# Attention's value product turned round: transposed probabilities stationary, V moving in plain 32-bit

## The chip, the cores and the metric

One core of a Trainium2 chip runs the whole program. The metric is device time in microseconds (us) of one execution, here the median of several. The engines of a core work from queues of their own and wait for each other by semaphores: TensorE (PE in the rows, its weight loads PEld), VectorE (DVE), ScalarE (ACT), GpSimd (POOL) and SyncE (SP), which only issues transfers here.

## What is computed

Two encoder layers over 1024 prompt rows and 256 sample rows, model width 1024. Of a layer, the attention of eight heads matters here; each head has 96 columns of queries and keys and 64 of values. Prompt and sample attend each to itself:

```python
def block(args):                      # 128 queries at a time
    qn_b, qr_b = args
    s = (jnp.einsum('bqhd,bkhd->bhqk', qn_b, k_nope)
         + jnp.einsum('bqhd,bkd->bhqk', qr_b, k_rope))
    p = jax.nn.softmax(s.astype(jnp.float32) * scale, axis=-1)
    return jnp.einsum('bhqk,bkhd->bqhd', p.astype(val.dtype), val)
```

Around it stand input projections, a spatial gating product, the output projection and a gated feed-forward product. Each layer's six modulation rows are a product of the condition with `w_mod`; most of them are computed during the first layer's attention.

## The kernel before

Rows lie in ten tiles of 128: eight of the prompt, two of the sample. A product to be exact in 32 bits is made of three in the one-pass format F32R: each operand is split in a high part and a low part (`product`, lines 595 to 597). GpSimd splits all weights (lines 580 and 582), ScalarE and VectorE split activations.

Attention is a pipeline of 80 units a layer (`STEPS`): eight heads of ten units, a unit being one tile of 128 queries. Units 0 to 7 of a head have eight key tiles, units 8 and 9 (the sample's) two. The order on each engine is written out in a loop over steps n. On TensorE a step has `scores` of unit n (six products of 512 columns, into one of two pairs of PSUM banks), `transpose_probs` of unit n-1 (eight transposes into banks 4 and 5) and half of `values` of an earlier pair of units. Between, `prep` transposes two tiles of the next head's queries or keys into bank 7, ten times a head. VectorE takes the row maximum (line 1536), ScalarE the exponential (1131).

The value product stands V as the stationary operand, its high and low part side by side as 128 columns, and moves the transposed probabilities of two units, 256 columns, once their low part and once their high part (lines 744 and 745). So the probabilities too are split: ScalarE writes the high part (1148), VectorE the low part (1547). V is split likewise (`v_hi`, `v_lo`). The product comes out with queries as columns; ScalarE copies it (1156), TensorE transposes it back in bank 7 (`transpose_values`, 759), ScalarE scales the low half (1166) and VectorE adds the high half, scaled by the inverted row sum, into the rows (1562).

In the first layer 40 modulation products run in the steps too (`modulation`, 774): 16 products into the columns 256 to 511 of bank 6, whose first half holds the value product. ScalarE copies one part (1107), VectorE adds the bias and the other part (1574, 1576), and counts `s_mrow`, which the next value product waits for. `MOD_WITHIN` and `MOD_END` place five of them in eight steps from step 5 on. GpSimd splits their weights two chunks ahead; the same two halves of the weight buffer take `w_out` next, each after the last modulation product that reads it.

At the end of attention SP loads the gated rows (`sgu_d`) into the space that probabilities and V held, after all `w_out` pieces. The merged rows are squared (1173), normed (1615, 1624), transposed (606) and multiplied by `w_out`.

Of the kernel before, what the change touches and what calls it, by code (L numbers as in the profile page):

```python
# [18 lines left out]
F32 = mybir.dt.float32  # L19
F32R = mybir.dt.float32r  # L20
# [4 lines left out]
P = 128  # L25
# [8 lines left out]
def trunk_program(nc, a, y_prompt, y_sample):  # L34
# [41 lines left out]
    with ctx:  # L76
# [19 lines left out]
        o_low = sb("o_low", [P, 2, VD])  # L96
# [40 lines left out]
        v_raw = att[:, 3968:3968 + NT * VD].rearrange("p (t c) -> p t c", c=VD)  # L137
        ot_buf = [att[:, 4608 + 256 * i:4864 + 256 * i] for i in range(2)]
# [6 lines left out]
        def pT(b): return [f[:, 4 * TOK + 2048 * b:4 * TOK + 2048 * (b + 1)].rearrange("p (k q) -> p k q", q=256) for f in hf]  # L145
        def v_prm(par): return hf[par][:, 4 * TOK + 4096:4 * TOK + 5120].rearrange("p (t c) -> p t c", c=P)
# [187 lines left out]
        PTB = [-(-BLKS[b][1] // 4) for b, _ in UNITS]  # L334
        NPT = sum(PTB)
# [7 lines left out]
        V_PROMPT_AT, V_SAMPLE_AT = 8, 4  # L343
# [6 lines left out]
        MOD_WITHIN, MOD_END = {}, {}  # L350
        for n in range(5, NS + 4):
            if len(MOD_WITHIN) + len(MOD_END) < NLH:
                if n % 2:
                    MOD_WITHIN[n] = len(MOD_WITHIN) + len(MOD_END)
                elif n % 8 == 0:
                    MOD_END[n] = len(MOD_WITHIN) + len(MOD_END)
        assert len(MOD_WITHIN) + len(MOD_END) == NLH
# [10 lines left out]

        def o_place(i): return 256 + i * P
# [49 lines left out]
        s_hv = sem("v_loaded")  # L419
# [3 lines left out]
        s_vh = sem("v_hi")  # L423
        s_vl = sem("v_lo")
# [3 lines left out]
        s_pt = sem("probs_transposed")  # L428
        s_pth = sem("probs_hi")
        s_ptl = sem("probs_lo")  # L430
        s_pv = sem("values_ready")
        s_ot = sem("values_copied")
        s_tr = sem("values_transposed")
        s_ri = sem("sums_inverted")
        s_oh = sem("low_half_scaled")
# [20 lines left out]
        DPP = 2 * HT_  # L456

# [15 lines left out]
        def _(sp):  # L473
# [38 lines left out]
            for l in range(L):  # L512
# [73 lines left out]
        def _(pe):  # L586
# [36 lines left out]
            for l in range(L):  # L623
# [56 lines left out]
                transposed = [l * H * NPREP, l * H * NBLK]  # L680

                def prep(h, i):
# [9 lines left out]
                    if h or i >= 8:  # L692
                        pe.wait_ge(s_htl, transposed[0])
                        if transposed[1]:
                            pe.wait_ge(s_od, transposed[1])
# [20 lines left out]
                def transpose_probs(h, s):  # L716
                    u = (l * H + h) * NU + s
                    pe.wait_ge(s_exp, u + 1)
                    n = (l * H + h) * NPT + sum(PTB[:s])
                    nk = BLKS[UNITS[s][0]][1]  # L720
                    before = PTB[s - 1] if s else PTB[-1]
                    for c in range(PTB[s]):
                        if n:
# [1020 lines left out]
```

## Time and profile before

| | |
|---|---|
| median of 3 runs | 3696.1 us (3693.67 to 3696.79) |
| profiled execution | 3700.85 us |
| its span, first to last instruction | 3699.0 us |
| TensorE busy in the span | 3358.4 us (91%) |
| VectorE, ScalarE, GpSimd busy | 1582.8, 1031.7, 1395.8 us |
| TensorE clock granted, mean | 0.958 |

Busy time of TensorE is modelled from pipelined instructions, so a busy TensorE is not one at its peak. How fast equal records follow each other is read from their starts in the timeline. A share over the whole span mixes stages with different limits, so stretches are cut out of it.

### The profile page before, as it was taken

What the parts mean: (1) busy time and instruction counts of PE and PEld (TensorE: products, weight loads), DVE (VectorE), ACT (ScalarE), POOL (GpSimd) and SP (SyncE); (2) the same over time, 40 slices, a digit from 0 to 9 for tenths busy, and PEclk for the clock granted to TensorE, in tenths of its full rate; (3) what the DMA queues carried; (4) which work ended last, traced back from release to release, by engine and by line L of the source; (5) the groups of instructions that cost most, each with busy time, mean ns of one, the idle gap of its engine ahead of it and who ended that gap; (6) DMA issues with size and microseconds to landing.
All of it is one profiled execution on the core that took longest, in us unless ns stands there. A gap on an engine that the chain in (4) does not pass through costs nothing. (4 is left out here: it accounts for less than half of the span.)

```text
span 3699.0 us, 48829 instructions
## 1 busy us (share of the span) xinstructions
PE 3358.4 (91%) x19532; PEld 3024.3 (82%) x19532; DVE 1582.8 (43%) x2807; ACT 1031.7 (28%) x2298; POOL 1395.8 (38%) x804
## 2 busy tenths in 40 slices
PE   5997888879899999999998978887989999999996
PEld 1987677767799998889988867776779999899996
DVE  3115677774333333533233146877333333352223
ACT  2323454563300101211004234776330010121001
POOL 2210577740454444545540302000045444455441
PEclk7998899989999999999999989998999999999998
DMA  6204544433322223322223134111232222233221
GB/s 206 70 21 145 150 137 132 155 101 86 115 79 75 75 69 84 113 83 75 80 65 104 58 116 133 27 37 61 75 114 79 76 75 69 83 123 92 80 75 63
DMA packets 397728, 337.90 MB, mean 91 GB/s; under 512 B 107192, under 2 KB 325000, under 8 KB 397504
## 3 DMA queue, kind: packets, MB, share of 16 engines
q1 hardware_dynamic: 249808, 233.18, 20.6%
q10 hardware_dynamic: 147696, 101.61, 9.4%
q8 instruction: 156, 2.56, 0.3%
q14 instruction: 68, 0.56, 0.0%
HBM read 282.87 MB, written 51.87 MB: 90 GB/s over the span
## 5 line engine op out<-in xcount | busy, mean ns | idle before, releaser
L580 POOL TENSOR_SCALAR w_hi<-raw 128x1024 fp32r<-128x1024 f32 (+2 forms) x400 | 436.8, 1092 | 2194.4 <-PE ps L597 2045.4
L582 POOL TENSOR_TENSOR w_lo<-raw,w_hi 128x1024 fp32r<-128x1024 f32 (+2 forms) x400 | 966.7, 2417 | 33.3
L595 PE MATMUL ps<-ht_lo,w_hi 128*128 128x320 f32 x2816 | 874.1, 310 | 5.2 <-DVE ht_lo L1358 3.2
L596 PE MATMUL ps<-ht_hi,w_lo 128*128 128x320 f32 x2816 | 872.2, 310 | 0.0
L597 PE MATMUL ps<-ht_hi,w_hi 128*128 128x320 f32 x2816 | 872.2, 310 | 0.0
L595 PE MATMUL ps<-w_lo,ht_hi 128*128 128x512 f32 (+2 forms) x2040 | 783.8, 384 | 59.4 <-DVE ht_lo L1358 24.3
L596 PE MATMUL ps<-w_hi,ht_lo 128*128 128x512 f32 (+2 forms) x2040 | 777.5, 381 | 0.0
L597 PE MATMUL ps<-w_hi,ht_hi 128*128 128x512 f32 (+2 forms) x2040 | 775.6, 380 | 0.0
L595 PEld LDWEIGHTS ps<-ht_lo,w_hi 128*128 128x128 f32 x2816 | 530.6, 188 | 8.1 <-DVE ht_lo L1358 3.9
L596 PEld LDWEIGHTS ps<-ht_hi,w_lo 128*128 128x128 f32 x2816 | 530.7, 188 | 1.6
L597 PEld LDWEIGHTS ps<-ht_hi,w_hi 128*128 128x128 f32 x2816 | 530.5, 188 | 0.0
L595 PEld LDWEIGHTS ps<-w_lo,ht_hi 128*128 128x128 f32 x2040 | 392.0, 192 | 129.9 <-DVE ht_lo L1358 25.9
L1667 DVE TENSOR_TENSOR ps<-ps,stage 128x320 f32<-128x320 f32 x176 | 87.5, 499 | 908.2 <-PE ps L597 899.6
L597 PEld LDWEIGHTS ps<-w_hi,ht_hi 128*128 128x128 f32 x2040 | 391.8, 192 | 65.0
L596 PEld LDWEIGHTS ps<-w_hi,ht_lo 128*128 128x128 f32 x2040 | 391.9, 192 | 61.5
L1683 DVE TENSOR_TENSOR tokm<-ps,tokm 128x512 f32<-128x512 f32 x400 | 275.8, 690 | 246.0 <-PE ps L597 246.0
L1271 ACT ACTIVATE stage<-ps 128x320 f32<-128x320 f32 x176 | 75.7, 437 | 924.5 <-PE ps L597 907.5
L1278 ACT ACTIVATE ht_hi<-ps 128x320 fp32r<-128x320 f32 x176 | 76.9, 438 | 555.5 <-DVE ps L1667 555.5
L606 PE MATMUL ps<-ident,tokm 128*128 128x128 f32 x580 | 106.7, 320 | 101.2 <-ACT tbank L935 47.5
L1547 DVE TENSOR_TENSOR ht_lo<-ps,ht_hi 128x512 fp32r<-128x512 f32 (+1 forms) x288 | 177.9, 653 | 35.5 <-ACT ht_hi L1148 34.6
L1536 DVE TENSOR_REDUCE stat<-ps 128x1 f32<-128x1024 f32 (+1 forms) x160 | 168.9, 1056 | 50.5 <-PE ps L597 50.0
L606 PEld LDWEIGHTS ps<-ident,tokm 128*128 128x128 f32 x580 | 79.0, 162 | 126.2 <-issue 37.1
(127 smaller groups left out, 3710.7 us busy)
## 6 DMA issues: line engine op xcount, KB each, us to landing
raw<-in_w_gate_dram SPq DMA_DIRECT2D x88, 512.0 KB, 3.8
raw<-in_w_up_dram SPq DMA_DIRECT2D x88, 512.0 KB, 3.8
raw<-in_w_down_dram SPq DMA_DIRECT2D x88, 512.0 KB, 3.5
raw<-in_w_mod_dram SPq DMA_DIRECT2D x80, 512.0 KB, 4.1
x_rows<-tokm ACTq DMA_DIRECT2D x30, 512.0 KB, 5.0
x_old<-x_rows ACTq DMA_DIRECT2D x30, 512.0 KB, 4.3
kv_rows<-stage ACTq DMA_DIRECT2D x20, 512.0 KB, 3.3
tokm<-kv_rows ACTq DMA_DIRECT2D x30, 320.0 KB, 4.1
```

Of the source, the lines that this page charges most:

```text
L580: pool.tensor_scalar(hi, r, 1.0, 0.0, ALU.mult, ALU.add).then_inc(s_whi, 1)
L582: pool.tensor_tensor(lo, r, hi.bitcast(F32), ALU.subtract).then_inc(s_w, 1)
L595: pe.matmul(out, lhs[0], rhs[1], start=first, stop=False)
L596: pe.matmul(out, lhs[1], rhs[0], start=False, stop=False)
L597: return pe.matmul(out, lhs[0], rhs[0], start=False, stop=last)
L606: ins = pe.transpose(ps[:, b, i * P:(i + 1) * P], src, ident[:, :])
L1271: act.activation(stage[:, c * 320:(c + 1) * 320], ps[:, c, 0:320], ACT.Silu).then_inc(s_sil, 1)
L1278: act.activation(act_ring(half, j % 4)[0][:, c * 320:(c + 1) * 320], ps[:, 2 + c, 0:320], ACT.Copy).then_inc(s_ah, 1)
L1536: link(dve.tensor_reduce(c, psf[:, (u % 2) * 1024:(u % 2) * 1024 + w], AX.X, ALU.max))
L1547: dve.tensor_tensor(lo, ps[:, 4 + c, 0:w * P].rearrange("p (k q) -> p k q", q=P), hi.bitcast(F32), ALU.subtract).then_inc(s_ptl, 1)
L1667: dve.tensor_tensor(up, up, stage[:, c * 320:(c + 1) * 320], ALU.mult).then_inc(s_a32, 1)
L1683: dve.tensor_tensor(f, ps[:, 4 + n % 2, :], f, ALU.add).then_inc(s_acc, 1)
```

## The change

Each unit is now multiplied alone. `values(h, s)` puts the transposed probabilities of one unit and one key tile, 128 by 128, as the stationary operand, and moves V's 64 columns, both as plain 32-bit numbers; eight such products (two for a sample unit) gather in bank 6 with queries as rows. Nothing of probabilities or V is split any more. `transpose_probs` fills bank 4 for ScalarE and bank 5 for VectorE, and each copies its four tiles (`probs_copy`). `attention_rows` inverts the row sum and scales the product straight into the rows. So V's split, the copy and the transposes of the result and the scaled low half are gone, and the pipeline is two steps shorter at its end. V's rows are double-buffered (`v_odd`), and the transposed probabilities lie in `gate_row` and `x_old`, which are free during attention.

The modulation products stand at the end of every odd step from 1 to 79 (`MOD_AT`). VectorE's two adds for them now both read PSUM: the first writes its sum back there. At the end, SP loads six tiles of gated rows after the last even head's values, and the other four after the last copies of probabilities have been transposed.

```diff
-        v_smp = sb("v_smp", [P, TS, P], F32R)
+        v_odd = sb("v_odd", [P, NT, VD])
...
-        v_raw = att[:, 3968:3968 + NT * VD].rearrange("p (t c) -> p t c", c=VD)
-        ot_buf = [att[:, 4608 + 256 * i:4864 + 256 * i] for i in range(2)]
+        v_rows = [att[:, 3968:3968 + NT * VD].rearrange("p (t c) -> p t c", c=VD), v_odd[:, :, :]]
+
+        pT = [x.rearrange("p (k q) -> p k q", q=P) for x in (gate_row[:, :], x_old[:, :, :].rearrange("p h c -> p (h c)"))]
...
+        PT_ACT = [s < 2 * NBLK - 1 for s in range(NU)]
+        PT_DVE = [s != 2 * NBLK - 2 for s in range(NU)]
...
+        MOD_AT = {2 * i + 1: i for i in range(NLH)}
...
-                sp.wait_ge(s_vl, 2 * H * (l + 1))
+                sp.wait_ge(s_pv, unit_no(l, H - 1, 0))
                 for t in range(4, NT - 1):
                     sp.dma_start(tokm[:, 1, t, :], sgu_d[t]).then_inc(s_sld[0], 16)
-
-                sp.wait_ge(s_pt, NPT * H * (l + 1))
+                sp.dma_start(tokm[:, 1, NT - 1, :], sgu_d[NT - 1]).then_inc(s_sld[2], 16)
+
+                sp.wait_ge(s_pta, act_copies(l + 1, 0, 0))
+                sp.wait_ge(s_ptd, dve_copies(l + 1, 0, 0))
                 for t in range(4):
                     sp.dma_start(tokm[:, 1, t, :], sgu_d[t]).then_inc(s_sld[1], 16)
-
-                sp.wait_ge(s_tr, NBLK * H * (l + 1))
-                sp.dma_start(tokm[:, 1, NT - 1, :], sgu_d[NT - 1]).then_inc(s_sld[2], 16)
...
-                            pe.wait_ge(s_ptl, n - before + 1 if c == 0 and before == 2 else n)
-                        for j in range(min(4, nk)):
-                            ins = pe.transpose(ps[:, 4 + c, j * P:(j + 1) * P], p_buf[u % 2][:, (4 * c + j) * P:(4 * c + j + 1) * P], ident[:, :])
-                        ins.then_inc(s_pt, 1)
-
-                def values(h, b, part):
...
-                    for k in range(part * nk // 2, (part + 1) * nk // 2):
-                        pe.matmul(ps[:, 6, 0:256], v[:, k, :], lo[:, k, :], start=k == 0, stop=False)
-                        ins = pe.matmul(ps[:, 6, 0:256], v[:, k, :], hi[:, k, :], start=False, stop=k == nk - 1)
-                    if part:
-                        ins.then_inc(s_pv, 1)
+                    w = min(4, BLKS[UNITS[s][0]][1])
+
+                    def four(bank, k0):
+                        for j in range(w):
+                            ins = pe.transpose(ps[:, bank, j * P:(j + 1) * P], p_buf[u % 2][:, (k0 + j) * P:(k0 + j + 1) * P], ident[:, :])
+                        return ins
+
+                    if PT_ACT[s]:
+                        if act_copies(l, h, s):
+                            pe.wait_ge(s_pca, act_copies(l, h, s))
+                        four(4, 0).then_inc(s_pta, 1)
+                    if PT_DVE[s]:
+                        if dve_copies(l, h, s):
...
+                        four(5, 4 if PT_ACT[s] else 0).then_inc(s_ptd, 1)
+
+                def values(h, s):
+
+                    k0, nk, _ = BLKS[UNITS[s][0]]
+                    u = unit_no(l, h, s)
+                    pe.wait_ge(s_pca, act_copies(l, h, s + 1))
+                    pe.wait_ge(s_pcd, dve_copies(l, h, s + 1))
+                    if s == 0:
+                        pe.wait_ge(s_hv[h % 2], 16 * (l * H // 2 + h // 2 + 1))
+                    if u:
+                        pe.wait_ge(s_od, u)
+                    if modulated[0]:
+                        pe.wait_ge(s_mrow, modulated[0])
+                    for k in range(nk):
+                        ins = pe.matmul(ps[:, 6, 0:VD], pT[u % 2][:, k, :], v_rows[h % 2][:, k0 + k, :], start=k == 0, stop=k == nk - 1)
+                    ins.then_inc(s_pv, 1)
...
-                def transpose_values(h, b):
...
-                    pe.wait_ge(s_ot, blocks)
+                    if units:
+                        pe.wait_ge(s_od, units)
...
-                for n in range(NS + 4):
+                for n in range(NS + 2):
                     if n < NS:
                         scores(*STEPS[n])
-                    if n >= 4 and n % 2 == 0 and n < NS + 3:
-                        values(STEPS[n - 4][0], STEPS[n - 4][1] // 2, 1)
+                    if n >= 2:
+                        values(*STEPS[n - 2])
...
-                    if n >= 3 and n % 2 and n < NS + 3:
-                        values(STEPS[n - 3][0], STEPS[n - 3][1] // 2, 0)
...
-                    if l == 0 and n in MOD_END:
-                        modulation(MOD_END[n], (n - 2) // 2)
+                    if l == 0 and n in MOD_AT:
+                        modulation(MOD_AT[n], n - 1)
...
+                def probs_copy(h, s):
+                    if PT_ACT[s]:
+                        u = unit_no(l, h, s)
+                        w = min(4, BLKS[UNITS[s][0]][1])
+                        if u >= 2:
+                            act.wait_ge(s_pv, u - 1)
+                        act.wait_ge(s_pta, act_copies(l, h, s + 1))
+                        act.activation(pT[u % 2][:, 0:w, :], ps[:, 4, 0:w * P].rearrange("p (k q) -> p k q", q=P), ACT.Copy).then_inc(s_pca, 1)
...
-                attention_squares(NBLK * H - 2)
...
-                    for c in range(PTB[s]):
-                        dve.wait_ge(s_pth, (l * H + h) * NPT + sum(PTB[:s]) + c + 1)
-                        w = min(4, nk)
-                        hi, lo = (x[:, 4 * c:4 * c + w, (s % 2) * P:(s % 2 + 1) * P] for x in pT(n % 2))
-                        dve.tensor_tensor(lo, ps[:, 4 + c, 0:w * P].rearrange("p (k q) -> p k q", q=P), hi.bitcast(F32), ALU.subtract).then_inc(s_ptl, 1)
...
+                        dve.tensor_copy(pT[u % 2][:, k0:k0 + w, :], ps[:, 5, 0:w * P].rearrange("p (k q) -> p k q", q=P)).then_inc(s_pcd, 1)
+
+                def attention_rows(h, s):
+
+                    u = unit_no(l, h, s)
+                    b, i = UNITS[s]
+                    c = stat[:, 4 + u % 4:5 + u % 4]
+                    dve.wait_ge(s_exp, u + 1)
+                    link(dve.reciprocal(c, c))
+                    dve.wait_ge(s_pv, u + 1)
+                    dve.tensor_scalar(tokm[:, 0, BLKS[b][2] + i, h * VD:(h + 1) * VD], ps[:, 6, 0:VD], c, None, ALU.mult).then_inc(s_od, 1)
...
-                    link(dve.tensor_tensor(rows, ps[0:2, 6, 256:512], tbank[0:2, c % 2, i % 2 * 256:(i % 2 + 1) * 256], ALU.add))
                     dve.wait_ge(s_ml, i + 1)
-                    dve.tensor_tensor(rows, rows, stage[0:2, HB + i % 2 * 256:HB + (i % 2 + 1) * 256], ALU.add).then_inc(s_mrow, 1)
+                    prod = ps[0:2, 6, 256:512]
+                    link(dve.tensor_tensor(prod, prod, tbank[0:2, c % 2, i % 2 * 256:(i % 2 + 1) * 256], ALU.add))
+                    dve.tensor_tensor(rows, prod, stage[0:2, HB + i % 2 * 256:HB + (i % 2 + 1) * 256], ALU.add).then_inc(s_mrow, 1)
...
+                    if n >= 2:
+                        attention_rows(*STEPS[n - 2])
...
-                    if l == 0 and n in MOD_END:
-                        modulation_rows(MOD_END[n])
+                    if l == 0 and n in MOD_AT:
+                        modulation_rows(MOD_AT[n])
```

TensorE, second layer, a step at an odd number in the kernel before, from the last of the scores: 759 transposes the value product back, 726 the probabilities, 744 and 745 multiply, 698 prepares the next head.

```order
L597 MATMUL ps<-ht_hi 128x512
L759 MATMUL ps<-ident,tokm 128x128 x2
L726 MATMUL ps<-ident,tokm 128x128 x8
L744 MATMUL ps<-ht_lo,ht_hi 128x256
L745 MATMUL ps<-ht_hi 128x256
...
L698 MATMUL ps<-ident,tokm 96x128 x2
```

The kernel after, the same place, 591 the last of the scores, 740 the value product, 715 the probabilities, 690 preparation:

```order
L591 MATMUL ps<-ht_hi 128x512
L740 MATMUL ps<-v_odd,gate_row 128x64 x8
L690 MATMUL ps<-ident,tokm 96x128 x2
L715 MATMUL ps<-ident,tokm 128x128 x8
```

The value product moved ahead of the transposes, eight instructions a unit, and the transposes of its result are gone.

VectorE, first layer, from one modulation's two adds (1574, 1576) through the next unit's row maximum (1536) in the kernel before; 1547 is the low part of the probabilities, 1562 the rows of the result:

```order
L1574 TENSOR_TENSOR stage<-ps,tbank 2x256
L1576 TENSOR_TENSOR stage<-stage 2x256
L1562 SCALAR_TENSOR_TENSOR tokm<-ps,stat,o_low 128x64 x2
L1547 TENSOR_TENSOR ht_lo<-ps,ht_hi 128x4x128 x2
L1524 TENSOR_TENSOR ht_lo<-ps,ht_hi 96x256
L1536 TENSOR_REDUCE stat<-ps 128x1
L1537 TENSOR_SCALAR stat<-stat 128x1
L1547 TENSOR_TENSOR ht_lo<-ps,ht_hi 128x4x128 x2
```

The kernel after, up to the two adds (1494, 1495) and the next maximum (1461); 1480 and 1482 are sums inverted and rows scaled, 1472 the copy of probabilities, 1454 preparation:

```order
L1461 TENSOR_REDUCE stat<-ps 128x1
L1462 TENSOR_SCALAR stat<-stat 128x1
L1480 RECIPROCAL stat<-stat 128x1
L1482 TENSOR_SCALAR tokm<-ps,stat 128x64
L1472 COPY gate_row<-ps 128x512
L1454 TENSOR_TENSOR ht_lo<-ps,ht_hi 96x256
L1494 TENSOR_TENSOR ps<-ps,tbank 2x256
L1495 TENSOR_TENSOR stage<-ps,stage 2x256
L1461 TENSOR_REDUCE stat<-ps 128x1
L1462 TENSOR_SCALAR stat<-stat 128x1
L1480 RECIPROCAL stat<-stat 128x1
```

The adds moved to the end of the step, and of them the second reads PSUM; the copy stands once for the two subtractions.

SP, the end of the first layer's attention, before:

```order
L509 DMA raw<-in_w_mod_dram 128x2x512 x4
L509 DMA raw<-in_w_out_dram 128x2x512 x8
L530 DMA tokm<-sgu_rows 128x512 x5
L534 DMA tokm<-sgu_rows 128x512 x4
L537 DMA tokm<-sgu_rows 128x512
L509 DMA raw<-in_w_gate_dram 128x8x128
```

and after:

```order
L504 DMA raw<-in_w_mod_dram 128x2x512 x4
L504 DMA raw<-in_w_out_dram 128x2x512 x8
L525 DMA tokm<-sgu_rows 128x512 x5
L526 DMA tokm<-sgu_rows 128x512
L531 DMA tokm<-sgu_rows 128x512 x4
L504 DMA raw<-in_w_gate_dram 128x8x128
```

The single tile moved ahead of the four; all of them still stand behind the eight pieces of `w_out`.

## Rows read from the trace of the kernel before

**Rows 1.** Stretch table, second layer, one head: engines busy (instructions), clock, DMA share, GB/s.

```profile
2374.00:2411.00 37.00, 32.20 (x221) 28.08 (x221) 29.68 (x66) 26.35 (x65) 0.00 (x0) 1.00 0.13 32
```

**Rows 2.** Line 1536, row maxima in each layer's attention: durations in ns, first and last start.

```profile
L1536 DVE TENSOR_REDUCE stat<-ps x80: 403/1213/1226, 397.1 to 809.5; 128x1 f32<-128x1024 f32 x64, 128x1 f32<-128x256 f32 x16
...
L1536 DVE TENSOR_REDUCE stat<-ps x80: 405/1210/1225, 2264.2 to 2560.9; 128x1 f32<-128x1024 f32 x64, 128x1 f32<-128x256 f32 x16
```

**Rows 3.** Waits in the second layer's attention, then the first's: us, times, longest.

```profile
PE ps L759 <- DVE ht_lo L1524: 28.9, 27, 1.5
...
PE ps L744 <- DVE stage L1576: 38.2, 27, 3.3
```

**Rows 4.** Timeline, TensorE, second layer: start us, us, engine, line, operation, count.

```profile
2404.75 0.39 PE L596 MATMUL ps<-ht_hi,ht_lo 96*128 96x512 f32 x1
...
2405.91 0.28 PE L744 MATMUL ps<-ht_lo 128*128 128x256 f32 x1
...
2406.87 0.38 PE L698 MATMUL ps<-ident,tokm 128*96 128x128 f32 x2
...
2407.09 1.04 PE L726 MATMUL ps<-ident,tokm 128*128 128x128 f32 x8
```

**Rows 5.** Stretch table for line 620 alone, plain 32-bit products: TensorE, loads, clock.

```profile
38.00:46.00 8.00, 8.00 (x19) 1.45 (x17) 1.00 0.00 1
```

**Rows 6.** Timeline, TensorE, first layer: spatial gating products of 128 moving columns.

```profile
301.59 0.27 PE L595 MATMUL ps<-ht_lo,ht_hi 128*128 128x128 f32 x1
301.70 0.28 PE L596 MATMUL ps<-ht_hi,ht_lo 128*128 128x128 f32 x1
```

**Rows 7.** Groups by line, second layer's attention, weight loads: busy us, mean ns, idle before.

```profile
L726 PEld LDWEIGHTS ps<-ident,tokm 128*128 128x128 f32 x544 | 62.6, 143 | 6.8 <-ACT tokm L1131 6.1 <-issue 0.4
...
L744 PEld LDWEIGHTS ps<-ht_lo 128*128 128x128 f32 x128 | 24.3, 190 | 0.5
```

**Rows 8.** Groups by line, second layer's attention, VectorE and ScalarE.

```profile
L1547 DVE TENSOR_TENSOR ht_lo<-ps,ht_hi 128x512 fp32r<-128x512 f32 x128 | 82.3, 685 | 12.3 <-ACT ht_hi L1148 11.6
...
L1131 ACT ACTIVATE tokm<-ps,stat 128x1024 f32<-128x1024 f32 x64 | 71.7, 1120 | 0.8 <-DVE stat L1537 0.8
L1148 ACT ACTIVATE ht_hi<-ps 128x512 fp32r<-128x512 f32 x128 | 69.6, 597 | 9.8 <-PE ps L726 9.0
...
L1524 DVE TENSOR_TENSOR ht_lo<-ps,ht_hi 96x256 fp32r<-96x256 f32 x72 | 30.2, 419 | 31.5 <-ACT ht_hi L1090 30.6
...
L1562 DVE SCALAR_TENSOR_TENSOR tokm<-ps,stat,o_low 128x64 f32<-128x64 f32 x80 | 18.7, 276 | 2.9 <-ACT o_low L1166 2.9
...
L1537 DVE TENSOR_SCALAR stat<-stat 128x1 f32<-128x1 f32 x80 | 12.3, 154 | 2.8
```

**Rows 9.** Timeline, first layer, a modulation product and what follows it.

```profile
476.64 0.28 PE L774 MATMUL ps<-w_lo,cs_split 128*34 128x256 f32 x1
...
478.51 0.38 PE L759 MATMUL ps<-ident,tokm 128*128 128x128 f32 x2
...
479.13 2.35 POOL L582 TENSOR_TENSOR w_lo<-raw,w_hi 128x1024 fp32r<-128x1024 f32 x1
...
479.86 1.89 DVE L1576 TENSOR_TENSOR stage<-stage 2x256 f32<-2x256 f32 x1
```

**Rows 10.** Timeline at the ends of the first and second attention, and DMA issues there.

```profile
809.49 0.40 DVE L1536 TENSOR_REDUCE stat<-ps 128x1 f32<-128x256 f32 x1
...
811.78 1.74 SPq L534 DMA_DIRECT2D tokm<-sgu_rows  x4
...
833.20 0.80 PE L595 MATMUL ps<-w_lo,ht_hi 128*128 128x512 f32 x1 [1.56 <-DVE ht_lo L1369]
...
2560.94 0.41 DVE L1536 TENSOR_REDUCE stat<-ps 128x1 f32<-128x256 f32 x1
...
2573.24 1.97 PE L606 MATMUL ps<-ident,tokm 128*128 128x128 f32 x8 [5.78 <-DVE tokm L1615]
...
tokm<-sgu_rows SPq DMA_DIRECT2D x5, 256.0 KB, 3.3
```

More of the change, by code:

```diff
@@ L333, in trunk_program @@
         NU = len(UNITS)
-        PTB = [-(-BLKS[b][1] // 4) for b, _ in UNITS]
-        NPT = sum(PTB)
+        PT_ACT = [s < 2 * NBLK - 1 for s in range(NU)]
+        PT_DVE = [s != 2 * NBLK - 2 for s in range(NU)]
+        NPA, NPD = sum(PT_ACT), sum(PT_DVE)
         STEPS = [(h, s) for h in range(H) for s in range(NU)]
@@ L342, in trunk_program @@
         PREP_LATE = {1: 0, 2: 1, 3: 2, 4: 4, 5: 5, 6: 7, 7: 8, 8: 9}
-        V_PROMPT_AT, V_SAMPLE_AT = 8, 4
+        QK_AT, V_AT = 8, 4
         def piece(i):
             return (i // 4, i % 4) if i < 8 else (i - 8, 4)
[L350 to L357, printed above, removed]
+        MOD_AT = {2 * i + 1: i for i in range(NLH)}
+        assert max(MOD_AT) < NS
         def prep_at(n, where):
@@ L418, in trunk_program @@
         s_hl = sem("head_loaded")
-        s_hv = sem("v_loaded")
+        s_hv = [sem(f"v_loaded{i}") for i in range(2)]
         s_prep = sem("head_transposed")
@@ L456, in trunk_program, with unit_no, act_copies, dve_copies @@
         DPP = 2 * HT_
+        def unit_no(l, h, s): return (l * H + h) * NU + s
+        def act_copies(l, h, s):
+            return (l * H + h) * NPA + sum(PT_ACT[:s])
+        def dve_copies(l, h, s): return (l * H + h) * NPD + sum(PT_DVE[:s])
         def after_product(eng, key):
@@ L762, in modulation @@
-                def modulation(i, blocks):
+                    w = min(4, BLKS[UNITS[s][0]][1])
[7 more added lines that the diff above has]
+                        four(4, 0).then_inc(s_pta, 1)
@@ L764, in modulation @@
+                modulated = [0]
+                def modulation(i, units):
                     c, part = divmod(i, 2)
                     pe.wait_ge(s_css, 1)
-                    pe.wait_ge(s_ot, blocks)
+                    if units:
+                        pe.wait_ge(s_od, units)
                     if i:
@@ L1132, in exponentials @@
                                    scale=SCALE, accum_out=stat[:, 4 + u % 4:5 + u % 4]).then_inc(s_exp, 1)
-                def pt_done(u):
-                    hh, s = divmod(u, NU)
-                    return hh * NPT + sum(PTB[:s + 1])
-                def probs_hi(h, s):
-                    n = ((l * H + h) * NU + s) // 2
-                    u = (l * H + h) * NU + s
-                    nk = BLKS[UNITS[s][0]][1]
-                    if n >= 2 and s % 2 == 0:
-                        act.wait_ge(s_pv, n - 1)
-                    for c in range(PTB[s]):
-                        act.wait_ge(s_pt, pt_done(u) - PTB[s] + c + 1)
-                        w = min(4, nk)
-                        act.activation(pT(n % 2)[0][:, 4 * c:4 * c + w, (s % 2) * P:(s % 2 + 1) * P],
-                                       ps[:, 4 + c, 0:w * P].rearrange("p (k q) -> p k q", q=P), ACT.Copy).then_inc(s_pth, 1)
@@ L1177, in _ @@
                 load_first(TP, NT, s_first_sample)
[L1178 to L1179 removed]
+                for h in range(2):
+                    load_v(h)
+                for n in range(NS + 2):
                     if prep_at(n, PREP_EARLY):
                         prep_hi(*prep_at(n, PREP_EARLY))
[L1182 to L1189 removed]
+                    if n % 2 == 0 and n >= 4 and STEPS[n - 4][0] == H - 1:
+                        attention_squares((n - 4) // 2)
                     if 1 <= n <= NS:
[L1191 removed]
+                        probs_copy(*STEPS[n - 1])
                     if n < NS:
```

172 lines of the change are left out of this document (32 added, 140 removed).

## The prediction, made before the changed kernel had run

> **What bounds the kernel now.** I read the stretch table first, because only the two attention stretches differ between the kernels. In a regular head of the second layer, which repeats every 37.0 us, TensorE is busy 32.2, VectorE 29.7 and ScalarE 26.4, at a granted clock of 1.00 [rows 1]. So no engine is full, and a cycle of waits sets the period. The row maxima, one per unit, give the length of each stretch: 412.4 us in the first layer and 296.7 in the second [rows 2]. The difference, 115.7, is what the 40 modulation products cost: 2.9 each.
>
> The waits say where the cycles close. In the second layer TensorE loses 28.9 us ahead of line 759, the transposes of the result, which share bank 7 with preparation and wait until VectorE has read it (1524). In the first it loses 38.2 us ahead of the value product, behind VectorE's last modulation add [rows 3]. That add has little to do, yet it took 1.89 us beside a GpSimd split of 2.35 us that began ahead of it and ended after it [rows 9]. The add works from SBUF to SBUF, like the split.
>
> **TensorE's own work, a head.** Busy times overlap, so I count spacings. Five score records lie between 2404.75 and 2405.91: .23 each. Eight value records of 256 columns lie between 2405.91 and 2406.87: .12. The pair of line 698 takes .22. Eight transposes take 1.04, less .17 that the last record hangs over: .87, or .109 each [rows 4]. Before, a head has 48 long score records (11.0), six short at half that (.7), 68 transposes (7.4), 20 of preparation (2.2), 68 value records (8.1) and ten transposes of the result (1.1): 30.5 of 37.0 us. Waits are the other 6.5.
>
> After, all but the last two terms stay: 21.3. The value product is new. A unit of the prompt has eight products of 64 columns, a sample unit two: 68 a head. How a plain 32-bit product is carried out shows at line 620: 19 records in 8.00 us of full TensorE, at clock 1.00 [rows 5], .42 each for 512 columns where a score record takes .23. There are two records to an instruction, and each takes two column times. So a head has 136 records, and 64 columns flow through in .42/512 x 64 = .053 us. But each record also needs a fresh load of 128 columns, so I expect the load to set the pace.
>
> **The price of a record** is the step on which everything hangs, because each .01 us of it makes 136 x 16 x .01 = 21.8 us. No row of before has a plain 32-bit load of 128 columns followed by so short a product. The nearest is the one-pass product of 128 columns, each with a new load: .11 apart, 301.59 to 301.70 [rows 6], though the same columns inside 512 would flow in .06. So there the load already sets the pace. I take .111. Loads of such operands are shown with 190 ns, those of transposes with 143 [rows 7]. Low end: if the load were hidden wholly, the columns and a start cost would remain, some .064 (half a 128-column spacing of .11, plus .009). High end: if a 32-bit load runs twice as long, .21. I take .111, as its row has the same number of columns in the load and a load for each record.
>
> The Trainium skill ("TensorE: Matmul & The Clock Gate", on LDWEIGHTS) gives a load as its columns over 1.2 GHz, 107 ns for 128; the row says .11. By its figure the sum would be some 9 us lower. The skill also ("FP8 and Floating Point Precision", "TensorE Precision Notes") has true FP32 as four passes through the array, and two records of two column times agree with it [rows 5]; by passes alone a product would take the time of the first rival below.
>
> **The head after.** Value records: 136 x .111 = 15.1, so TensorE's work is 36.4 a head. For a full step it is 1.38 + 1.78 + .87 + .22 = 4.25. VectorE's step holds the maximum 1.21, its negation .15, one copy .69, rows .28, inversion .15 and preparation .42: 2.9. ScalarE's holds 1.12 with its sum .21, one copy .60 and preparation .38: 2.3 [rows 8]. So TensorE becomes the bound, with 1.3 us to spare in each step. The removed splits of probabilities, results and V on VectorE and ScalarE save nothing directly; they only make this slack.
>
> Which waits remain? The value product of unit n-2 now follows the scores of n, 1.38 us that cover a copy of .69. Beside units 8 and 9 the scores last only .7 or .35, so the products of units 7 and 9 stand behind VectorE's copy and a preceding maximum, by .7 and .6; two preparations that come early wait .2 each. That makes 1.7 a head. The wait at 759 is gone with its instruction, and what is late next is TensorE itself. V's rows arrive a head ahead (double buffer): cover over 30 us against a transfer of some 3; without it, about 4 us a head. Head: 36.4 + 1.7 = 38.1, against 37.0: +1.1, or **+19 us** over 16 heads (first layer alike).
>
> **Modulation.** Sixteen records take 476.64 to 478.51, 1.87 us [rows 9]; 39 of the 40 lie within the stretch of maxima: 72.9. After each product come scores of 1.38 and then a value product that waits for VectorE's adds. Both adds now read PSUM; the one that did before (1574) is not among the rows that GpSimd held, and I put each at .41, as the smallest maximum over the same port [rows 2]. ScalarE's copy, then two adds, against 1.38: .15 exposed, in 31 of them. In the eight that precede short scores, 1.2. Sum 72.9 + 4.7 + 9.6 = 87.2, against 115.7: **-28.5 us**.
>
> **Ends.** In the second layer 12.3 us pass from the last maximum to the transposes of merged rows, 2560.94 to 2573.24 [rows 10]. There the pipeline is two steps shorter and the result is not turned back: I take off 3.6 (a step of sample scores, transposes and copy, some 1.8, twice). In the first layer, 23.7 us pass from 809.49 to 833.20. The last modulation product now stands at step 79, the very end. It frees the last half of the weight buffer, so on SP and GpSimd a `w_out` split of some 3.5 us and its piece follow, and SP's ten tiles of gated rows stand behind that (four issues took 1.74, .435 each; landing 3.3). Product 4.2 + split 3.5 + pieces .45 + 4.35 + landing 3.3 = 15.8, then squares and norm 1.7 and the transposes and splits before the first product 9.7: 27.2, **+3.5**. Together -.1.
>
> **Sum.** 19 - 28.5 - .1 = -9 or so, rounding included. The profiled execution, 3700.85, was 4.75 above the median of 3696.1; 3700.85 - 9 = 3692, which stands to the median as **3687**. With +-.005 on the record (11 us) and +-10 on the modulation's exposure, the forecast's own range is 3672 to 3704.
>
> **Rivals.**
> 1. *Short loads*: records at .064. For it: columns alone need .053, and transposes' loads are shorter. Against: [rows 6] has the load as the pace. TensorE's work falls by 6.4 a head to 30.0, less than a head took before, and some of the 6.5 of waits comes back; half way between 1.7 and 6.5 gives 34.1 a head, -64: about 3620.
> 2. *Long loads*, the side on which it is slower: a plain 32-bit load or the switch between its two passes takes longer than the one-pass load. At .119 (the spacing of the old 256-column records) +17: 3704. At .214, +224: 3911. It breaks even from .115, and is slower by more than can be measured from .119. For it: no row shows such a load at this width, and a 32-bit operand has to be delivered in two parts. Against: at line 620, 17 loads of a two-column 32-bit operand are busy 1.45 us in all, .085 each [rows 5], so such a load has no large fixed price; what it costs by the column stays open.
> 3. *The modulation wait stays*: GpSimd's splits hold VectorE's second add though it reads PSUM, since its other operand and its result lie in SBUF. Before, the wait was 38.2 over 40, .96 each [rows 3]. With .96 for .15 in 31 steps, +25: 3712. Against: it was an add with both operands in SBUF that waited.
> 4. *The clock falls*: short products with loads between them could bring the granted clock from 2.4 to 1.2 GHz for a tenth of the 709 us; 71 us at half speed do 35 us of work: +35, 3722. Against: 1.00 throughout a head that idles 4.8 us [rows 1].
>
> **How the numbers follow.** Forecast 60%, rival 1 8%, rival 2 14%, rival 3 13%, rival 4 5%. Within .2% is 3688.7 to 3703.5, about what a measurement of this kernel can tell from no change. The forecast's centre lies just below that: .31 faster, .26 same, .03 slower. Rival 1 adds .08 to faster; rival 2 gives .02 to same and .12 to slower; 3 and 4 add .18 to slower. Faster .39, same .28, slower .33. The range 3660 to 3740 leaves out rival 1 and rival 2 above a record of some .135, 18% together.
>
> **What would show it right or wrong.** In the profile after, value records of line 740 should start .111 apart; the head in the second layer should repeat every 38.1, with TensorE's largest wait well under 10 us in all and clock 1.00; the stretch of maxima there should be some 305, in the first layer 392. Line 1495 should last about .41, and not follow GpSimd's splits. The gaps at the ends should be 8.7 and 27. A record of .12 or more turns the sign; so does a line 1495 near 1 us.

## The result, and the profile after

The changed kernel took 3729.99 us in the median of four runs (3724.57 to 3730.76), beside 3694.89 for the kernel before: a ratio of 1.0088, with an interval of 1.0071 to 1.0106. In a second, longer series it took 3727.58 beside 3696.31, ratio 1.0083 (1.0069 to 1.0097). So it is 31 to 35 us slower. The forecast was 9 us faster; the time lies inside the range, on the other side of no change.

| | before | after |
|---|---|---|
| profiled execution's span | 3699.0 us | 3722.8 us |
| TensorE busy in the span | 3358.4 us | 3443.1 us |
| VectorE, ScalarE busy | 1582.8, 1031.7 us | 1471.4, 894.3 us |
| second layer, regular head | 37.0 us | 38.3 us |

The stretch table of the changed kernel cuts the program at the row maxima (line 1461, which answers to line 1536 in [rows 2]) and at the first output product behind them. Its columns are as in [rows 1]. The last row is one regular head of the second layer.

```profile
394.10:802.00 407.90, 381.91 (x2798) 339.88 (x2798) 229.38 (x534) 160.00 (x353) 271.75 (x161) 0.97 0.40 125
802.00:834.00 32.00, 13.59 (x77) 10.93 (x77) 17.35 (x31) 11.39 (x24) 13.90 (x8) 0.65 0.54 167
834.00:2276.80 1442.80, 1357.55 (x7644) 1242.70 (x7644) 509.69 (x830) 281.68 (x583) 546.07 (x312) 0.96 0.29 88
2276.80:2588.40 311.60, 297.89 (x2174) 271.61 (x2174) 195.12 (x456) 144.97 (x314) 14.18 (x9) 0.97 0.14 37
2588.40:3722.80 1134.40, 1074.36 (x6212) 990.14 (x6212) 391.65 (x603) 183.06 (x368) 467.56 (x264) 0.97 0.28 85
...
2424.00:2462.30 38.30, 37.29 (x281) 34.05 (x279) 24.96 (x59) 17.78 (x40) 0.00 (x0) 1.00 0.12 31
```

The reader is to see TensorE in the last row: 37.29 of 38.30 us, against 32.20 of 37.00 in [rows 1], at the same full clock. TensorE has become the bound, and VectorE and ScalarE have a third of the time or more to spare.

### The profile page after: what moved, and what is told of

Read it like the earlier page. It is cut to its first block and busy times, and to the rows that moved or that the text cites. A ratio compares the mean times of both kernels' runs of the same rounds, so it can differ in the third digit from the quotient of the medians.

```text
span 3722.8 us, 50332 instructions
## 1 busy us (share of the span) xinstructions
PE 3443.1 (92%) x20460; PEld 3116.9 (84%) x20460; DVE 1471.4 (40%) x2711; ACT 894.3 (24%) x1882; POOL 1391.5 (37%) x804
## 5 line engine op out<-in xcount | busy, mean ns | idle before, releaser
L1101 ACT ACTIVATE tokm<-ps,stat 128x1024 f32<-128x1024 f32 (+1 forms) x160 | 157.1, 982 | 31.0 <-DVE stat L1462 31.0
```

The source lines that it names most:

```text
L1101: act.activation(p_buf[u % 2][:, 0:w], psf[:, (u % 2) * 1024:(u % 2) * 1024 + w], ACT.Exp, bias=stat[:, u % 4:u % 4 + 1], scale=SCALE, acc ...
```

## The experiments

**Both kernels once more.** One trace of each kernel leaves open what is the change and what is one execution. So both were profiled a second time.

> The changed kernel once more. In the first pair of traces the changed kernel is 23.8 us longer, and 12 of these lie outside attention, where the code is the same: 833.9 to 976 took 142.1 us at a mean granted clock of 0.91 against 136.8 at 0.95, and 1980.5 to 2276 took 295.5 at 0.91 against 288.0 at 0.95. Theory A, the clock's low stretches there fall by chance: in this second trace the two stretches differ from 142.1 and 295.5 by more than 1 us, and the ratio to before is nearer 1.006 than 1.009. Theory B, they follow from the change: the same two durations within 1 us and a ratio of 1.009. Both theories: value records .111 apart, a head of the second layer every 38.3 us, row maxima of the second layer spread over 311 us, of the first over 408.

> The kernel before once more, for a second trace. Ratio 1.000. Theory A (the clock's low stretches outside attention fall by chance): 833.2 to 970 and 1976 to 2264 differ from 136.8 and 288.0 us by more than 1 us. Theory B: the same within 1 us. Both: a head of the second layer every 37.0 us.

Ratios 1.0083 (1.0069 to 1.0097) and 1.0001 (.9990 to 1.0012). The same five stretches, of the kernel before in its second trace:

```profile
398.20:799.50 401.30, 343.24 (x2354) 301.70 (x2354) 297.56 (x582) 224.05 (x547) 293.09 (x169) 0.95 0.43 133
799.50:823.20 23.70, 11.71 (x60) 8.88 (x58) 12.44 (x32) 15.78 (x38) 0.00 (x0) 0.66 0.42 126
823.20:2261.60 1438.40, 1354.28 (x7644) 1239.55 (x7644) 508.94 (x831) 281.67 (x583) 546.08 (x312) 0.97 0.29 88
2261.60:2558.10 296.50, 254.23 (x1713) 220.97 (x1714) 231.84 (x502) 209.54 (x507) 14.19 (x9) 0.98 0.15 38
2558.10:3691.20 1133.10, 1069.19 (x6211) 986.21 (x6209) 391.43 (x605) 187.62 (x383) 467.01 (x264) 0.97 0.28 85
```

and of the changed kernel in its second trace:

```profile
393.90:799.40 405.50, 378.91 (x2798) 336.81 (x2798) 229.21 (x533) 159.80 (x353) 271.81 (x161) 0.98 0.40 126
799.40:831.60 32.20, 13.54 (x76) 10.88 (x76) 17.32 (x31) 11.40 (x24) 13.90 (x8) 0.65 0.53 167
831.60:2274.00 1442.40, 1358.28 (x7644) 1242.96 (x7644) 509.07 (x830) 281.71 (x583) 545.99 (x312) 0.96 0.29 88
2274.00:2588.20 314.20, 299.53 (x2174) 272.74 (x2174) 195.03 (x455) 144.91 (x314) 14.21 (x9) 0.97 0.14 37
2588.20:3722.60 1134.40, 1074.87 (x6212) 990.48 (x6212) 391.47 (x603) 182.99 (x369) 467.25 (x264) 0.97 0.28 85
```

For the changed kernel theory B held (1442.8 and 1442.4 between the attentions), for the kernel before theory A. And its first layer moved: the row maxima that spread over 412.4 us in [rows 2] spread over 401.3 here. The trace on which the whole sum had been made was long there by 11 us.

**The adds alone.** The one edit, in the kernel before, is

```diff
-                    link(dve.tensor_tensor(rows, ps[0:2, 6, 256:512], tbank[...], ALU.add))
                     dve.wait_ge(s_ml, i + 1)
-                    dve.tensor_tensor(rows, rows, stage[...], ALU.add).then_inc(s_mrow, 1)
+                    prod = ps[0:2, 6, 256:512]
+                    link(dve.tensor_tensor(prod, prod, tbank[...], ALU.add))
+                    dve.tensor_tensor(rows, prod, stage[...], ALU.add).then_inc(s_mrow, 1)
```

> The kernel before with one part of the change alone: VectorE's two adds for a modulation product both read PSUM, the first writing its sum back there. Theory: the old second add, 1.0 us in the middle and up to 2.6 beside a GpSimd split, is what 38.2 us of waits ahead of the value product and 14.4 ahead of the modulation product end with; at .41 us each of 40 products gives back .6 us or more, so the row maxima of the first layer spread over some 388 us in place of 412, and the time is 24 us shorter, ratio .9935. Rival: ScalarE's copy of the other part, or VectorE's queue ahead of the adds, is late next, and the wait only changes its name: 0 to 6 us shorter, ratio above .998.

It took 3671.80 us, ratio .9932 (.9918 to .9946): 24.5 us faster than the kernel before, and the fastest of the study's kernels that leave nothing out. Its row maxima in both layers, its second add, and its wait ahead of the value product (us, times, longest):

```profile
L1536 DVE TENSOR_REDUCE stat<-ps x80: 402/1220/1225, 397.0 to 777.0; 128x1 f32<-128x1024 f32 x64, 128x1 f32<-128x256 f32 x16
...
L1536 DVE TENSOR_REDUCE stat<-ps x80: 402/1210/1225, 2239.0 to 2536.0; 128x1 f32<-128x1024 f32 x64, 128x1 f32<-128x256 f32 x16
...
L1577 DVE TENSOR_TENSOR stage<-ps,stage x40: 411/411/414, 424.5 to 738.3; 2x256 f32<-2x256 f32 x40
...
PE ps L744 <- DVE stage L1577: 23.2, 32, 3.1
```

The add is .411 to .414 us in all 40 cases, and the first stretch falls to 380.0. The wait in [rows 3] doesn't vanish, though: 23.2 of 38.2 us are left; ScalarE's copy and two adds still stand between the product and the next value product.

The gain is not the wait alone. The same stretch of the kernel before (first trace) and with the new adds:

```profile
397.10:809.50 412.40, 349.31 (x2353) 306.74 (x2354) 308.63 (x582) 224.05 (x547) 291.89 (x169) 0.94 0.42 130
...
397.00:777.00 380.00, 337.20 (x2353) 296.40 (x2354) 272.87 (x581) 223.83 (x547) 289.19 (x169) 0.97 0.46 141
```

The granted clock is .97 in the mean there, against .94 and .95 in the two traces of the kernel before. By the clock records of the traces, TensorE stood at 1.2 GHz for 23 us of this stretch, against 54 and 40, so part of the gain goes with the clock.

**The adds put back, in the changed kernel** (the same edit reversed).

> The changed kernel with the two adds as they were before (the second one SBUF to SBUF). Theory: the second add is slowed beside GpSimd again (about 1.0 us in the middle in place of .41) and the value product waits for it, so 39 products cost .6 us more each: +23 us, ratio to before about 1.015. Rival: at its new place the add is covered by the scores, and its length decides nothing: within 5 us of the changed kernel, ratio 1.008 to 1.010.

3746.53 us, ratio 1.0133 (1.0119 to 1.0148): 17 to 19 us slower than the changed kernel. The second add, SBUF to SBUF again, and the row maxima of the first layer:

```profile
L1494 DVE TENSOR_TENSOR stage<-stage x40: 411/778/2575, 412.0 to 830.2; 2x256 f32<-2x256 f32 x40
...
L1461 DVE TENSOR_REDUCE stat<-ps x80: 404/1210/1225, 397.5 to 823.6; 128x1 f32<-128x1024 f32 x64, 128x1 f32<-128x256 f32 x16
```

The stretch is 426.1, 18 to 21 us longer. Where they stand shows head by head. The fourth to sixth head with the old adds, then the fifth of the changed kernel:

```profile
557.90:619.30 61.40, 55.11 (x361) 50.06 (x361) 34.84 (x69) 19.80 (x44) 36.43 (x21) 0.86 0.31 97
619.30:669.20 49.90, 47.56 (x361) 42.55 (x361) 30.78 (x70) 19.69 (x44) 32.80 (x20) 1.00 0.45 143
669.20:728.60 59.40, 55.13 (x360) 49.63 (x359) 32.97 (x69) 19.80 (x44) 35.80 (x21) 0.86 0.31 98
```

```profile
606.40:657.10 50.70, 47.71 (x358) 42.42 (x358) 29.43 (x71) 19.71 (x44) 32.65 (x20) 1.00 0.45 141
```

The fifth head, at the full clock, is no longer with the old adds than with the new ones. Nearly all of the added time is in the fourth and the sixth, each at a mean clock of .86. In the fourth, TensorE stood still for 2.3 us behind a slow add, and .6 us after the value product began the clock was granted at 1.2 GHz for 13.7 us (604.6 to 618.3):

```profile
604.02 2.22 PE L740 MATMUL ps<-v_odd,gate_row 128*128 128x64 f32 x12 [2.31 <-DVE stage L1494]
```

So in the changed kernel the rival was right for most heads, where the scores cover the slow add, and the loss goes with the clock in two of them. That the wait made the clock fall is suggested by their order; no run separates the two.

The adds are the part of the change that pays, by 17 to 25 us in either kernel. They lay rightly in the sum; everything else together costs not 19 us, but 3727.6 or 3730.0 less 3671.8: 56 to 58. Against the trace with the new adds, whose clock in the first stretch is about the changed kernel's (.97; .97 and .98), the changed kernel's traces are 25.5 to 27.9 us longer in the row maxima of the first layer, 14.6 to 17.2 in those of the second, 8.3 to 8.5 at the end of the first and 4.1 to 4.5 between the attentions.

**Is it the records of the value product?** Half of them left out, and all of them doubled (the matmul's start and stop flags follow the loop):

```diff
-                    for k in range(nk):
+                    for k in range(nk // 2):                      # after_half_values
+                    for r, k in enumerate(list(range(nk)) * 2):   # after_twice_values
...
```

> The changed kernel with the value product over the first half of the key tiles alone (its rows come out wrong, 68 records of a head are left out). Theory: TensorE's records set the period of a head, 68 x .111 = 7.5 us of them go, a head of the second layer takes 31 to 32.5 us in place of 38.3, and the time is 93 to 120 us shorter: ratio to before .976 to .984. Rival: a cycle of waits between engines sets the period, as in the kernel before: a head stays above 36 us and the time within 40 us of the changed kernel, ratio above .997.

> The changed kernel with every record of the value product issued twice (the rows come out doubled). Theory (records of TensorE set the period at .111 each): 136 x .111 = 15.1 us more a head, less at most the 1.7 us in which TensorE waits: 51.7 to 53.4 us a head in the second layer, 214 to 241 us in all, ratio to before 1.066 to 1.074. Rival: part of it falls into waits for other engines, a head below 48 us, ratio below 1.05.

They took 3621.68 us, ratio .9798 (.9781 to .9814), and 3973.11, ratio 1.0745 (1.0719 to 1.0771). A regular head of the second layer with half of the records:

```profile
2325.40:2357.70 32.30, 29.86 (x211) 26.52 (x210) 24.53 (x59) 17.80 (x39) 0.00 (x0) 1.00 0.15 36
```

and with twice as many:

```profile
2574.60:2627.70 53.10, 52.35 (x416) 49.27 (x415) 25.03 (x59) 17.87 (x40) 0.00 (x0) 1.00 0.09 23
```

The 136 added records lengthen a head by 53.1 - 38.3 = 14.8 us, .109 each: TensorE's records set the period, and a record costs what had been forecast. Over the whole program that is 243 to 246 us more than the changed kernel, just above the 214 to 241 of the theory. Of the 68 that were left out, 6.0 of 7.5 us a head come back, and waits take the rest.

**Where the modulation products stand.** First their old steps in the changed kernel:

```diff
-        MOD_AT = {2 * i + 1: i for i in range(NLH)}
+        MOD_AT = {n: i for i, n in enumerate([n for n in range(5, NS) if n % 2 or n % 8 == 0][:NLH])}
```

> The changed kernel with its 40 modulation products at the steps that they had before (5, 7, 8, 9, 11 and so on to 67, in place of every odd step from 1 to 79). Theory: the long end of the first layer (32.0 us from the last row maximum to the first output product, 23.7 before) comes from the last modulation product at step 79, which holds the last w_out pieces and the gated rows behind them; with the last product at step 67 the end takes 20.5 us, the rest stays, and the time is 11 to 12 us below the changed kernel, ratio to before about 1.005. Rival: w_out and the gated rows are late for another reason, or the denser products cost in the stretch what the end gives: ratio 1.008 as before, end 30 us or stretch 10 us longer.

3723.04 us, ratio 1.0071 (1.0057 to 1.0085): 5 to 7 us below the changed kernel, not 11 to 12. The intervals of the two ratios overlap, so the reading rests on the stretches of the trace. The last maximum, the norm that waits for the gated rows, and the first output product:

```profile
807.60 0.41 DVE L1461 TENSOR_REDUCE stat<-ps 128x1 f32<-128x256 f32 x1
...
817.58 1.67 DVE L1533 TENSOR_SCALAR tokm<-tokm,stat 128x512 f32<-128x512 f32 x4 [1.49 <-DMA tokm<-sgu_rows]
...
828.92 0.80 PE L589 MATMUL ps<-w_lo,ht_hi 128*128 128x512 f32 x1 [1.56 <-DVE ht_lo L1299]
```

The end is 21.3 us in place of 32.0, so the theory of the end held. The stretch ahead of it is 412.5 (395.1 to 807.6), 5 to 7 us longer than the changed kernel's, and so half of the gain is lost there; some 2.4 us of it are the fortieth product, which had stood behind the last maximum. Then the products were kept away from the short scores:

```diff
+        MOD_AT = {n: i for i, n in enumerate([10 * h + s for h in range(H - 1) for s in (0, 2, 3, 5, 6, 9) if h + s][:NLH])}
```

> The changed kernel with six modulation products a head at units 0, 2, 3, 5, 6 and 9, over by step 66, so that none stands before the short scores of a sample unit. Theory: 1.0 us of each head's wait goes (the value product after short scores waits 1.2 us for the adds), 8 us in all, and the end of the first layer falls from 32.0 to 20.5: 19 us below the changed kernel, ratio to before 1.003; no placement brings it below before, because the value product itself costs TensorE 1.3 us a head more. Rival: GpSimd's splits, 7 us for each product, are then late, and the stretch gets longer by what was gained: ratio 1.006 or more.

3720.10 us, ratio 1.0063 (1.0050 to 1.0077), some 8 to 10 us below the changed kernel. Its row maxima of the first layer:

```profile
L1461 DVE TENSOR_REDUCE stat<-ps x80: 408/1223/1227, 395.3 to 803.1; 128x1 f32<-128x1024 f32 x64, 128x1 f32<-128x256 f32 x16
```

The end fell again (803.1 to 824.98, 21.8 us), but the stretch is 407.8 and not 8 us less. The waits of 1.2 us at unit 7 were gone; behind the products at units 9 and 0 the next maximum comes 2.3 and 3.3 us later than at the same place of the second layer, against 1.87 of records. No placement that was tried makes a product cheaper than 2.3 us in the mean.

**Is there room for them before?** Each product's records twice:

```diff
-                    for k in range(KT):
+                    for k in list(range(KT)) * 2:
```

> The changed kernel with the 16 records of every modulation product issued twice, one pass behind the other, the second over the first. Theory: TensorE is full in the attention of the changed kernel, so the 1.87 us of another pass stand in the time whole: 40 x 1.87 = 75 us more than the changed kernel, row maxima of the first layer spread over 480 us in place of 406 to 408, ratio to before about 1.029. Rival: some of it falls into the waits for the adds: 30 us or less.

> The kernel before with both adds from PSUM (3671.8 us), and with the 16 records of every modulation product issued twice. Theory: here TensorE waits 6.5 us a head, and a modulation product of 1.87 us cost 2.08 us with all its waits; part of another pass falls into waits, 15 to 50 us more in place of 75, ratio to before .997 to 1.007. Rival: the waits lie behind each other, so that TensorE's place for a modulation product is as dear as in the changed kernel: 75 us more, ratio 1.013.

3802.73 us, ratio 1.0284 (1.0262 to 1.0307), for the changed kernel: 73 to 75 us more. The kernel before with the new adds took 3736.31, ratio 1.0105 (1.0086 to 1.0124): 64.5 us more than 3671.8. The theory failed here: the waits of TensorE in the kernel before hide 10 us of another 75, not 25 to 60. A product is nearly as dear there.

## Why the prediction was wrong, step by step

The forecast by its own parts, beside both pairs of traces (each after less before, us):

| stretch | forecast | first pair | second pair |
|---|---|---|---|
| up to the first row maximum | 0 | -3.0 | -4.3 |
| row maxima, first layer | 9.5 - 28.5 = -19 | -4.5 | +4.2 |
| from there to the first output product | +3.5 | +8.3 | +8.5 |
| on to the second layer's first maximum | 0 | +11.8 | +4.0 |
| row maxima, second layer | +9.5 | +14.9 | +17.7 |
| the rest | -3.6 | -3.7 | +1.3 |
| sum | -9.6 | +23.8 | +31.4 |

**The price of a record was right.** Forecast .111; the sixteen records of a unit take 2427.10 - 2425.37 = 1.73 us, .108 each, up to the next instruction. These are TensorE's rows in a head of the second layer, which answer to [rows 4]:

```profile
2425.37 1.90 PE L740 MATMUL ps<-v_odd,gate_row 128*128 128x64 f32 x16
2427.10 0.38 PE L690 MATMUL ps<-ident,tokm 128*96 128x128 f32 x2
```

The rival of short loads and that of long loads both fall by it. The regular head was right too: 38.3 for 38.1.

**The step from a regular head to sixteen failed.** The prediction put +1.1 on every head. In the second layer six heads cost 1.3 each, but the last costs 2.9 (29.4 before, 32.3 after) and the first 4.0 and 6.9. The last head has no preparation. There the kernel before ran 3.3 us a step in the mean of all nine and the changed kernel 3.6. In its full steps TensorE's records, 1.38 + 1.78 + .87, hold the changed kernel at 4.0, as two value products in a row show:

```profile
2577.14 1.89 PE L740 MATMUL ps<-v_odd,gate_row 128*128 128x64 f32 x16
...
2581.14 1.89 PE L740 MATMUL ps<-v_odd,x_old 128*128 128x64 f32 x16
```

The price of a full step stood in the prediction, and it was not set against the heads that differ. For the first head, these are the stretch rows of the kernel before (first trace) and then of the changed kernel:

```profile
2264.20:2309.50 45.30, 34.66 (x209) 29.52 (x209) 31.98 (x62) 27.46 (x62) 15.02 (x9) 0.86 0.32 87
```

```profile
2276.80:2326.10 49.30, 42.84 (x275) 38.48 (x275) 25.00 (x57) 19.92 (x42) 14.18 (x9) 0.83 0.28 75
```

It has 66 records more, and the granted clock is lower in the mean, .83 for .86 (.81 for .85 in the second traces). The kernel before with the new adds settles how much is the clock's:

```profile
2239.00:2284.60 45.60, 35.62 (x209) 30.23 (x210) 31.09 (x63) 27.05 (x62) 14.32 (x9) 0.81 0.30 83
```

It and the changed kernel's first trace both have some 17 us of this head at 1.2 GHz, and the changed kernel takes 3.7 us more. Its second trace has 19.5 us at 1.2 GHz and takes 2.5 us more again (51.8). So with the same time at the lower level 3.7 us are left, where the prediction had 1.1.

**The modulation term was mis-sized, in its base first.** The 115.7 us that 40 products had cost, from [rows 2], came from one execution; the second trace gives 401.3 - 296.5 = 104.8. That alone takes 11 of the 28.5 us away, and the first trace had 54 us of the stretch at 1.2 GHz where the second had 40: part of what the prediction read as the price of the products goes with the clock. The mechanism behind the term was right as far as the add goes: one that reads PSUM is not held by GpSimd's splits. (The split of [rows 9] ended at 481.48, .27 us before the add did, and not after it; GpSimd's next one had begun at 481.44.) Of the changed kernel, line 1495, and the wait of the value product behind it:

```profile
L1495 DVE TENSOR_TENSOR stage<-ps,stage x40: 411/412/413, 407.5 to 807.7; 2x256 f32<-2x256 f32 x40
```

```profile
PE ps L740 <- DVE stage L1495: 15.1, 39, 1.2
```

So the third rival falls. A product, though, costs the changed kernel 96.3 us for 39 (407.9 - 311.6), 91.3 in the second trace: 2.3 to 2.5 each, where the forecast had 2.24 and where the kernel before with the same adds has 83.0 for 40 (380.0 - 297.0), 2.1. The timeline of one product shows the chain that was put at .15:

```profile
582.46 0.28 PE L758 MATMUL ps<-w_hi,cs_split 128*34 128x256 f32 x1
...
582.77 0.38 ACT L1085 ACTIVATE stage<-ps 2x256 f32<-2x256 f32 x1 [0.51 <-PE ps L758]
...
583.28 0.42 DVE L1494 TENSOR_TENSOR ps<-ps,tbank 2x256 f32<-2x256 f32 x1 [0.56 <-ACT stage L1085]
...
583.73 0.41 DVE L1495 TENSOR_TENSOR stage<-ps,stage 2x256 f32<-2x256 f32 x1
...
584.29 1.97 PE L740 MATMUL ps<-v_odd,gate_row 128*128 128x64 f32 x16 [0.17 <-DVE stage L1495]
```

The profile puts down .17 to the wait, as forecast. Yet the last score record starts at 583.73, and the value product follows it by .56, where in a step without modulation it follows by .24: .32 are lost. Its first weight load stands at 584.26 in the trace, so that it was not done ahead of the wait. Unit 7's wait of 1.2 us came as worked out. Unit 9's products cost some .7 more than the forecast had.

**The end of the first layer was right in its mechanism and short by 4.8 us.** These are its rows, as the prediction walked them, to be held against [rows 10]:

```profile
801.99 0.41 DVE L1461 TENSOR_REDUCE stat<-ps 128x1 f32<-128x256 f32 x1
...
806.39 0.28 PE L758 MATMUL ps<-w_hi,cs_split 128*34 128x256 f32 x1
...
806.86 1.05 POOL L574 TENSOR_SCALAR w_hi<-raw 128x1024 fp32r<-128x1024 f32 x1 [6.18 <-PE ps L758]
...
810.83 3.32 SPq L525 DMA_DIRECT2D tokm<-sgu_rows  x5
...
814.77 2.14 SPq L531 DMA_DIRECT2D tokm<-sgu_rows  x4
...
822.61 1.68 DVE L1533 TENSOR_SCALAR tokm<-tokm,stat 128x512 f32<-128x512 f32 x4 [4.85 <-DMA tokm<-sgu_rows]
...
833.96 0.80 PE L589 MATMUL ps<-w_lo,ht_hi 128*128 128x512 f32 x1 [1.56 <-DVE ht_lo L1299]
```

SP begins the gated rows 8.8 us behind the last maximum (forecast 8.15), its ten issues last till 816.91, 6.1 us (forecast 4.35), and from there to the norm are 5.7 us (forecast 3.3). The rest, 11.4 us, is as forecast. The end of the second layer, 8.5 us from 2588.37 to 2596.91, is what was forecast too (8.7). In the second pair it is 3.5 us shorter as well (12.1 and 8.5); the code behind it, the same in both kernels, took 1121.0 us there before and 1125.9 after, which hides it in the last row of the table.

**Outside attention the prediction put nothing**, and there are 4.0 to 11.8 us between the two attentions, where both kernels run the same 7644 records of TensorE. What differs is how long these were busy: 1357.55 and 1358.28 us in the changed kernel, and 1354.28 in the second trace of the kernel before, whose first has 1346.68 (shown at the end). The two traces of the kernel before differ by 7.4 us there, so this term is in good part the execution, and partly perhaps the change; the last section comes back to it. The 3 to 4 us that the changed kernel's two traces save ahead of the first maximum are no gain either: the traces of its variants have that maximum at 395 to 398 us, the kernel before at 396 to 398.

The fourth rival, a falling clock, did not come in the regular heads (1.00), and in the mean of the second layer's stretch it is .97 for .98. In the first layer's the clock rose, from .94 and .95 to .97 and .98.

Taken together, the step that failed is the sum's first term, a regular head's +1.1 put on all sixteen: the second layer's eight cost 14.9 to 17.7 us in place of 9.5. Beside it the modulation term was mis-sized: 19.4 and 13.5 us came back in place of 28.5 (115.7 less 96.3, 104.8 less 91.3). The end of the first layer was 4.8 us too short. Against a forecast gain of 9 us that was enough to turn the sign. The second rival, a record above .115, was what the prediction called the side on which it is slower, and it did not happen.

## What to carry to other kernels

Before a gain is worked out as a difference between two stretches of one trace, it should be known how much that stretch moves from one execution to the next: here 11 us of 412. A change that fills the engine that had been waiting does not cost the same everywhere: here 1.3 us in a regular head, 2.9 in the last and 4.0 or more in the first. So its price is to be worked out for each kind of stretch, not for the regular one alone. The granted clock is to be read with each stretch too, since a short wait and a fall of the clock stood together here: two heads with waits of 2.3 and 1.5 us were 9 to 11 us longer. And where a change bundles a cheap edit with a structural one, the cheap edit is worth being run alone: the two adds from PSUM gave 24.5 us by themselves, and the turned value product took all of it and more.

## What the runs showed of the hardware that was not expected

The same code between the two attentions took 1431.0 us in the first trace of the kernel before:

```profile
833.20:2264.20 1431.00, 1346.68 (x7644) 1233.90 (x7644) 508.48 (x830) 281.08 (x583) 544.39 (x312) 0.97 0.30 88
```

In the other traces it took 1438.4 (before, second), 1438.3 (with the new adds), 1442.8, 1442.4 and 1442.7 (the changed kernel twice, and with the old steps), 1440.7 (products moved), 1438.4 (modulation records twice), and 1437.4 to 1441.8 in the four others. The records are the same, and their time goes with the share of the stretch in which the clock was granted at 1.2 GHz, by the clock records of the traces: 76 us of it in the 1431.0, 100 us in both of 1438.4, 108 us in the three of 1442.4 to 1442.8, so that each further us at this level goes with about a third of a us (the four others have 99 to 109). Changed kernels stand at both 1438.4 and 1442.8, and one kernel's two executions at 1431.0 and 1438.4, so whether the turned value product has a part of its own in it stays open.

An add of 2 x 256 elements with both operands in SBUF took from .41 to 2.6 us, in three traces of two kernels (.78 to 1.01 us in the middle); each of the 82 that took over .45 us ran beside a split of GpSimd. With one operand in PSUM it took .411 to .414 in three traces of two kernels, though 27 to 34 of each trace's 40 ran beside a split as well. The Trainium skill ("GPSIMD Engine Reference", "Specifications") says that GpSimd's SBUF interfaces are shared with VectorE and names contention with VectorE's instructions of two SBUF inputs; the runs agree.
